# Modulation weights as the stationary operand, group norm and filter interleaved behind a scan, and sine stages ahead of it

**Profile.** One profiled execution on the slowest core, in us unless ns is written; L12 is line 12 of the kernel. 1 busy time (PEld: TensorE's weight loads), 2 busy tenths in 40 slices (PEclk: granted clock), 3 DMA queues, 4 the chain that ended last, 5 costly groups with the idle time before them and its releaser, 6 DMA issues.

```text
span 2309.8 us, 30916 instructions
## 1 busy us (share of the span) xinstructions
PE 2015.3 (87%) x13189; PEld 1704.7 (74%) x13189; DVE 1136.7 (49%) x1458; ACT 757.7 (33%) x918; POOL 106.6 (5%) x161
## 2 busy tenths in 40 slices
PE   6789989986779997888988867789999999999996
PEld 2766656664669986666766646688989989899895
DVE  1645443435665546445434456644545445454454
ACT  1332222223234434222222331333433334344332
POOL 3011001000020000101001000000000000000000
PEclk9889998897989998699898979799999999999998
DMA  8403332242155553122222321435555555556552
GB/s 270 148 25 111 111 111 91 92 137 84 37 162 187 189 188 104 57 74 84 64 93 92 122 62 51 132 108 193 166 190 174 174 193 172 176 171 191 179 168 82
DMA packets 247417, 301.27 MB, mean 130 GB/s; under 512 B 8427, under 2 KB 224080, under 8 KB 247152
## 3 DMA queue, kind: packets, MB, share of 16 engines
q1 hardware_dynamic: 240112, 286.28, 38.9%
q0 software_dynamic: 4192, 11.28, 1.6%
q10 hardware_dynamic: 2976, 1.73, 0.3%
HBM read 297.69 MB, written 1.57 MB: 130 GB/s over the span
## 4 chain that ended last, share of the span: by engine, by line
PE 77%; DVE 13%; ACT 5%; issue 4%; DMA 1%; ACTq 0%; DVEq 0%; SPq 0%
PE PS L662 13%; PE PS L663 12%; PE PS L664 12%; PE PS L705 6%; PE PS L975 5%; PE PS L976 5%; PE PS L977 5%; PE PS L830 2%; DVE WL L1363 2%; ACT WH L1086 2%; PE PS L780 2%; PE PS L827 2%; PE PS L848 1%; DVE WL L1372 1%; DMA WRING<-in_w_ada 1%
## 5 line engine op out<-in xcount | busy, mean ns | idle before, releaser
L662 PE MATMUL PS<-HTH,WH 128*128 128x256 f32 x2448 | 724.0, 296 | 90.4 <-DVE WL L1372 38.0
L1363 DVE TENSOR_TENSOR WL<-WRING,WH 128x2048 fp32r<-128x2048 f32 (+1 forms) x213 | 460.3, 2162 | 529.9 <-ACT WH L1086 528.0
L663 PE MATMUL PS<-HTL,WH 128*128 128x256 f32 x2448 | 706.8, 289 | 0.0
L664 PE MATMUL PS<-HTH,WL 128*128 128x256 f32 x2448 | 706.2, 288 | 0.0
L1086 ACT ACTIVATE WH<-WRING 128x2048 fp32r<-128x2048 f32 (+1 forms) x213 | 385.8, 1811 | 686.0 <-PE PS L664 438.9
L662 PEld LDWEIGHTS PS<-HTH,WH 128*128 128x128 f32 x2448 | 480.9, 196 | 112.1 <-issue 77.9
L663 PEld LDWEIGHTS PS<-HTL,WH 128*128 128x128 f32 x2448 | 482.2, 197 | 0.7
L664 PEld LDWEIGHTS PS<-HTH,WL 128*128 128x128 f32 x2448 | 481.4, 197 | 0.0
L705 PE MATMUL PS<-WRING,CONDT 128*2 128x256 f32 x768 | 198.4, 392 | 6.7 <-DMA WRING<-in_w_ada 5.6
L975 PE MATMUL PS<-WH,AH 128*128 128x512 f32 x440 | 171.9, 391 | 13.6 <-DVE WL L1363 13.6
L977 PE MATMUL PS<-WL,AH 128*128 128x512 f32 x440 | 171.3, 389 | 0.0
(11 more groups left out here) (318 smaller groups left out, 2175.3 us busy)
## 6 DMA issues: line engine op xcount, KB each, us to landing
WRING<-in_exp_w_in SPq DMA_DIRECT2D x80, 1024.0 KB, 5.4
WRING<-in_w_ada SPq DMA_DIRECT2D x48, 1024.0 KB, 5.3
WRING<-in_w_in SPq DMA_DIRECT2D x42, 1024.0 KB, 5.6
WRING<-in_exp_w_out SPq DMA_DIRECT2D x40, 1024.0 KB, 5.0
WRING<-in_ffn_w_in SPq DMA_DIRECT2D x22, 1024.0 KB, 5.1
WRING<-in_ffn_w_out SPq DMA_DIRECT2D x11, 1024.0 KB, 5.0
WRING<-in_w_o SPq DMA_DIRECT2D x8, 1024.0 KB, 5.0
WRING<-in_exp_w_in SPq DMA_DIRECT2D x16, 512.0 KB, 3.8
```

What stands on the lines that cost most here:

```text
L662: mm(out, h[:, kb, c], hi[:, kb, :], start=kb == 0, stop=False)
L663: mm(out, h[:, kb, c], lo[:, kb, :], start=False, stop=False)
L664: last = mm(out, s[:, kb, c], hi[:, kb, :], start=False, stop=kb == k - 1)
L1363: tt(WL[:, m % 2, 0:k * w], WRING[:, n % RING, 0:k * w], WH[:, m % 2, 0:k * w].bitcast(F32), ALU.subtract)\
```

**Timings so far.**

| | before |
|---|---|
| time, median of 3 runs | 2322.9 us (2321.09 to 2323.04) |
| profiled execution, its own time | 2311.55 us |
| its span | 2309.8 us |
| granted TensorE clock, mean | 0.917 |
| TensorE busy | 2015.3 us (87%) |
| VectorE busy | 1136.7 us (49%) |
| ScalarE busy | 757.7 us (33%) |
| GpSimd busy | 106.6 us (5%) |
| chain that ended last | TensorE 77%, VectorE 13%, ScalarE 5%, issue 4%, DMA 1% |
| w_ada product (L705), 768 records | 198.4 us busy |

**Computes.**

```python
mod = silu(cond) @ w_ada[l] + b_ada[l]            # cond: 2 rows of 1024; w_ada[l]: 1024 x 6144
shift1, scale1, gate1, shift2, scale2, gate2 = split(mod, 6)
p = (x * (1 + scale1) + shift1) @ w_in[l]          # parts for the scan, the convolution and two gates
y0, y1 = wkv_scan(forward), wkv_scan(backward)     # 8 heads of 64
y32 = y0 + y1                                      # group norm over each head
y_n = (y32 - mean) * rsqrt(var + GN_EPS) * gn_w + gn_b
y_a = (y_n + bonus) * (sigmoid(g_low) @ g2)
hid = sin(feats @ f1 + fb1)                        # feats: 128 x 33, hid: 128 x 64
hid = sin(hid @ f2 + fb2)
kf = rfft(window * (hid @ f3))                     # filters, by products with a DFT matrix
y_b = two convolutions with kf, each times a gate
x = ln(a * x + gate1 * ((sig(g_a) * (y_a @ w_pa) + sig(g_b) * (y_b @ w_pb)) @ w_o))
x = ln(a * x + gate2 * ffn(x * (1 + scale2) + shift2))   # dense in layer 0, 8 experts in layer 1
```

**Change tried.** The w_ada product has its operands exchanged: 128x128 blocks of w_ada are loaded as weights, and the two condition columns are streamed. Its result is in columns at once, so `line` and `turn` and the split form of the condition go. Behind the scan, the four quarters of the filter item (two products, two spectra) stand between the parts of the group norm, and the barrier between them is gone; buffers and PSUM banks are placed anew for it. The two sine stages stand between the first w_in tiles of the layer.

```diff
 def schedule():
     for j in range(ADA_HEAD):
-        sched.append(("ada", 0, j, 0, 2))
-        sched += [("turn", 0, j - 1), ("col", 0, j - 1)] if j else [("bias",)]
-        sched += [("ada", 0, j, 1, 2), ("row", 0, j)]
-    sched += [("turn", 0, ADA_HEAD - 1), ("col", 0, ADA_HEAD - 1), ("consts",), ("params", 0), ("barrier",)]
+        sched += [("ada", 0, j, 0, 1), ("row", 0, j)]
+        sched += [] if j else [("bias",)]
+        sched.append(("col", 0, j))
+    sched += [("consts",), ("params", 0), ("barrier",)]
...
-        sched += [("in", l, i) for i in range(5)] + [("keys", l), ("in", l, 5), ("key_norms", l), ("in", l, 6)]
+        sched += [("in", l, i) for i in range(3)] + [("sine", l, 0), ("in", l, 3), ("in", l, 4)]
+        sched += [("keys", l), ("sine", l, 1), ("in", l, 5), ("key_norms", l), ("in", l, 6)]
...
-                after = [(1, ("line", m, i)), (3, ("turn", m, i)), (5, ("col", m, i))]
+                after = [(2, ("col", m, i))]
...
-        sched += [("barrier",), ("gn", l, 0), rest[0][0], ("gn", l, 1), rest[0][1], rest[1][0], ("gn", l, 2), rest[1][1],
-                  rest[2][0], ("sines", l), rest[2][1]]
-        sched += [("barrier",), ("filter", l), ("conv", l, 0), ("conv", l, 1)]
+        sched += [("barrier",), ("gn", l, 0), ("filter", l, 0), ("gn", l, 1), rest[0][0], ("filter", l, 1), ("gn", l, 2), rest[0][1],
+                  ("filter", l, 2), rest[1][0], ("gn", l, 3), rest[1][1], ("filter", l, 3), rest[2][0], ("gn", l, 4), rest[2][1],
+                  ("turn_z", l)]
+        sched += [("conv", l, 0), ("conv", l, 1)]
...
 # TensorE: ada
-                if split(n):
-                    h, s = tile_view(WH, split_no[n] % 2, n), tile_view(WL, split_no[n] % 2, n)
-                else:
-                    w = tile_view(WRING, n % RING, n)
-                for kb in range(KB * part // parts, KB * (part + 1) // parts):
-                    if split(n):
...
-                    else:
-                        last = mm(PS[0:2, bank_of[n], 0:256], CONDT[:, kb::8], w[:, kb, :], start=kb == 0, stop=kb == KB - 1)
+                w = tile_view(WRING, n % RING, n)
+                work = [(b, kb) for b in range(2) for kb in range(KB)]
+                for b, kb in work[len(work) * part // parts:len(work) * (part + 1) // parts]:
+                    last = mm(PS[:, bank_of[n], 2 * b:2 * b + 2], w[:, kb, b * P:(b + 1) * P], CONDT[:, kb::8],
+                              start=kb == 0, stop=kb == KB - 1)
...
 # TensorE: filter, in quarters (0 and 1: products, 2 and 3: spectra)
+                    if part == 0:
+                        pe.wait_ge(f3_in, 32 * (l + 1))
+                        pe.wait_ge(ev("sines_done"), 2 * l + 2)
+                    else:
+                        pe.wait_ge(ev("gn_eps"), l + 1)
+                    for q in range(2):
+                        last = mm(PS[:, (4 if part == 0 else 2) + q, :], HD1[:, 1, :], F3[:, 2 * part + q, :], start=True, stop=True)
...
 # ScalarE: the gate of the group norm is copied out of PSUM, the spectra are copied in two parts
+                    fn(GATE[:, :, :].rearrange("p (a b) t -> p a (b t)", a=2), PS[:, 6:8, :], ACT.Copy).then_inc(ev("gate_copied"), 1)
...
+                    fn(KF[:, o, 0:2, :], PS[:, first:first + 2, :], ACT.Copy).then_inc(ev("kf"), 1)
+                    fn(KF[:, o, 2, :], PS[:, third, :], ACT.Copy).then_inc(ev("kf"), 1)
...
 # VectorE: col
-                dve.wait_ge(ev("ada_turn"), l * ADA + j + 1)
+                dve.wait_ge(tile_done, n + 1)
```

More of the change, by code:

```diff
@@ L284, in build @@
         CONDT = sb("CONDT", [P, 16])
-        CONDS = sb("CONDS", [P, KB, 4], F32R)
-        ADAR = sb("ADAR", [4, 2, 256])
         A2 = sb("A2", [P, DR])
@@ L291, in build @@
         FB = sb("FB", [HID, 2])
+        HD1 = sb("HD1", [HID, 2, T])
+        HDT = sb("HDT", [HID, 2, T])
         RW_ = sb("RW_", [P, KB, NE])
@@ L348, in build @@
         S0P = lane(6144, "S0P", [P, 2, HD])
-        TMP = at(15872, "TMP", [P, 4, TOK])
-        TMP2 = at(16896, "TMP2", [P, 4, TOK])
-        TMP3 = at(17920, "TMP3", [P, 4, TOK])
+        TMP = at(19968, "TMP", [P, 4, TOK])
+        TMP2 = at(20992, "TMP2", [P, 4, TOK])
+        TMP3 = at(18944, "TMP3", [P, 4, TOK])
         YAH = at(22016, "YAH", [P, 4, TOK], F32R)
         YAL = at(23040, "YAL", [P, 4, TOK], F32R)
+        GATE = at(23040, "GATE", [P, 4, TOK])
         F3 = at(25088, "F3", [HID, 4, DR])
-        HS = at(2048, "HS", [P, 4, DR])
+        HS = at(0, "HS", [P, 4, DR])
         CT1 = at(2048, "CT1", [P, G, DR])
@@ L361, in build @@
         YBL = at(6144, "YBL", [P, 4, TOK], F32R)
-        HD1 = at(24576, "HD1", [HID, 2, T])
-        HDT = at(24832, "HDT", [HID, 2, T])
         MGT = at(7680, "MGT", [P, 2, TOK])
@@ L885, in gn @@
                 if part == 0:
-                    head_sums(YT, 1, 2).then_inc(ev("gn_ps"), 1)
+                    head_sums(YT, 1, 2).then_inc(ev("gn_mean"), 1)
                     for b in range(4):
@@ L889, in gn @@
                                   start=True, stop=True)
-                    last.then_inc(ev("gn_ps"), 1)
+                    last.then_inc(ev("gn_gate"), 1)
                 elif part == 1:
                     pe.wait_ge(ev("gn_sq"), l + 1)
-                    head_sums(TMP, 1, 4).then_inc(ev("gn_ps"), 1)
-                else:
[L895 to L909, removed]
-                turn_z(l, 0)
[L911 to L916, removed]
+                    head_sums(TMP, 1, 2).then_inc(ev("gn_var"), 1)
+                elif part == 2:
+                    pe.wait_ge(ev("gate_copied"), l + 1)
+                    pe.wait_ge(ev("rk_prod"), l + 1)
+                    head_sums(TMP3, 0, 6).then_inc(ev("gn_bonus"), 1)
@@ new lines, in sine, with filt @@
+            def sine(l, part):
+                if part == 0:
+                    mm(PS[0:HID, 6, 0:T], F1[:, :], FEATS[:, :], start=True, stop=True).then_inc(ev("sines_ps"), 1)
+                else:
+                    pe.wait_ge(ev("sines_done"), 2 * l + 1)
+                    mm(PS[0:HID, 7, 0:T], F2[:, :], HD1[:, 0, :], start=True, stop=True).then_inc(ev("sines_ps"), 1)
+            def filt(l, part):
+                if part in (0, 1):
+                    if part == 0:
+                        pe.wait_ge(f3_in, 32 * (l + 1))
+                        pe.wait_ge(ev("sines_done"), 2 * l + 2)
+                    else:
+                        pe.wait_ge(ev("gn_eps"), l + 1)
+                    for q in range(2):
+                        last = mm(PS[:, (4 if part == 0 else 2) + q, :], HD1[:, 1, :], F3[:, 2 * part + q, :], start=True, stop=True)
+                    last.then_inc(ev("filt_ps"), 1)
+                else:
+                    o = part - 2
+                    first, third = ((4, 6), (2, 7))[o]
+                    pe.wait_ge(ev("filt"), 2 * l + o + 1)
+                    if o == 0:
+                        pe.wait_ge(ev("bonus_read"), l + 1)
+                    mm(PS[:, first, :], DFT[:, 0, :], HS[:, 2 * o, :], start=True, stop=True)
+                    mm(PS[:, first + 1, :], DFT[:, 1, :], HS[:, 2 * o, :], start=True, stop=True)
+                    mm(PS[:, third, :], DFT[:, 2, :], HS[:, 2 * o + 1, :], start=True, stop=True)\
+                        .then_inc(ev("spec_ps"), 1)
@@ L918, in turn_z, with first_turn @@
+            def first_turn(l):
+                pe.wait_ge(act_read, read_no[number["in", l, 21, 0]])
+                turn_z(l, 0)
             def turn_z(l, o):
@@ L931, in conv @@
                 else:
-                    pe.wait_ge(ev("kf"), 2 * l + 2)
+                    pe.wait_ge(ev("kf"), 4 * l + 4)
                 for g in range(G):
@@ L948, in merge @@
                 if i == 0:
+                    pe.wait_ge(ev("ya_lo"), l + 1)
                     pe.wait_ge(ev("yb_lo"), 2 * l + 2)
@@ L1063, in _ @@
                     product(number["in", a[0], a[1], 0], HTH, HTL, a[2], a[3])
-                elif what in ("gates", "resid", "z", "affine", "later", "row", "line", "mix", "split", "col", "keys", "values"):
+                elif what in ("gates", "resid", "z", "affine", "later", "row", "mix", "split", "col", "keys", "values"):
                     pass
                 else:
-                    {"cond": cond, "bias": bias, "consts": consts, "params": params, "ada": ada, "key_norms": key_norms, "turn": turn, "ht": ht, "wprep": wprep, "scan": scan,
-                     "gn": gn, "sines": sines, "ht_done": ht_done, "filter": filt, "conv": conv, "merge": merge, "o": out_proj, "router": router}[what](*a)
+                    {"cond": cond, "bias": bias, "consts": consts, "params": params, "ada": ada, "key_norms": key_norms, "ht": ht, "wprep": wprep, "scan": scan,
+                     "gn": gn, "sine": sine, "ht_done": ht_done, "filter": filt, "turn_z": first_turn, "conv": conv, "merge": merge, "o": out_proj, "router": router}[what](*a)
         @block.scalar
@@ L1113, in cond @@
                 act.sem_inc(ev("cond_silu"), 1)
```

(103 more changed lines are left out.)

**Forecast.** TensorE was taken to bound the kernel where the change acts, except between scan and convolution. Head +14, scans +4 and -24 behind the scans sum to -6, so 2317 us, range 2288 to 2362.

**Outcome.** Run time went up by 5.6%.

The kernel became slower: 2451.4 us median of four runs (2437.2 to 2462.92) against 2321.99 us (2317.5 to 2323.04), a ratio of 1.0558 with a 95% interval of 1.0483 to 1.0633. The kernel before is given by the median of four runs here, and the trace of the kernel after is of the fastest of its four, 14 us under their median.

A forecast was written before the change was run, and what follows sets the result against it.

The forecast's parts named there:

- +14 us in the head: Head: six w_ada tiles in a row stay at the lower clock, +18, less some 4 of waits for rows and turns.
- +4 in the scans: Scan stages: 40 tiles gain about 8 us; tiles at the lower clock lose as much or a little more.
- -24 behind them: Behind both scans: 15 us a layer from overlap, less about 3 for sines in the stage before, -12 a layer.
- the router's narrow products: Router: 8-column products 0.21 us apart, clock 0.50 with TensorE busy throughout; taken as the sign that the head stays low.
- one in eight tiles' worth low: Scans: if one in eight of the 40 tiles' worth runs at the lower clock, the loss equals or slightly exceeds the gain.
- strongest way to be slower: Scans: narrow products let the clock fall; half of 40 tiles take 3.4 us more, +68, perhaps +50 with slack, about 2360.
- price of 0.3 to 0.4 us a tile: w_ada product: at full clock a tile gains at most this much; at the lower clock it loses about 3 us.
- The overlap of group norm and filter: Behind the scan: reciprocal (6.56 us) and filter product (7.21 us) overlap, sines leave, one barrier goes; 15 us a layer.
- the sines ahead: Stage before each scan: the sines moved there cost about 3 us a layer, taken off the gain behind the scan.

**Why the prediction was wrong.**

**The main cause.** The forecast was 2317 us, with 2362 as the top of its range: +14 us in the head, +4 in the scans, -24 behind them. The change is 5.6% slower because its w_ada product streams two columns for each loaded block, and with it TensorE's clock fell to 1.2 GHz even while the engine was busy. With 128 columns streamed in place of two, of which two are used, and all else as in the change, the kernel took 2274.75 us instead of 2451.4 (0.9815 instead of 1.0558 of the kernel before), and the clock in layer 0's scan stage was 0.93 instead of 0.66.

**The head was right.** The forecast took the head to stay at the lower clock, for +14 us, from the router's narrow products, which stood 0.21 us apart and never raised the clock. Measured: +15.7 us, with w_ada records 0.214 us apart. The six tiles in a row, from which it was worked out, took 41.1 us where they had taken 27.1 with their waits for rows and turns, 14.0 more. With 128 columns in the scans and two in the head alone, the kernel took 16.25 us more than with 128 everywhere.

**The scans were the step that failed.** The forecast said that "the wide products and scan products between should hold the clock most of the time", with one in eight tiles' worth low, for +4 us. It was +81.4 and +43.2 us, +124.6 in all. Of the w_ada records 493 of 768 ran at the lower clock in layer 0's scan stage and 302 of 512 in layer 1's, by the trace's clock at the start of each: six in ten, not one in eight. The scan's own products, which go on between the pieces, did not hold the clock up. In the kernel before, the clock read 1.00 in three windows of 5 us with w_ada as the fill (4.88 to 5.00 us busy), but there the w_ada product itself streamed 256 columns; the forecast gave the scan's products the credit for a clock that the w_ada product had kept up.

**What else ran slow.** The forecast priced mainly the w_ada pieces themselves. In layer 0's scan stage TensorE's busy time rose by 87.5 us (328.96 to 416.49), while it idled 6.1 us less. Of the rise, 41.1 is the w_ada product (96.24 and 6.90 for the turning before, 144.23 after); the other 46.4 is all the rest, scan products and w_in tiles that did the same work with more of it at the lower clock. The change against its form with 128 columns, which has the same records, says it more sharply: 105.3 us more busy in this stage, of which 40.4 is the w_ada product (103.79 to 144.23) and 64.8 everything else. Neighbouring records overlap a little, so these splits are good to some us. The forecast did name this mechanism as its strongest way to be slower, with half of the 40 tiles low, for about 2360 us, but priced it too small twice over: more of the tiles were low, and everything beside them paid as much or more. (By its own price of 0.3 to 0.4 us a tile, the gain of the 40 tiles at full clock would have been 12 to 16 us and not 8; beside +124.6 this does not matter.)

**Behind the scans, about right, with some luck.** The overlap of group norm and filter was put at 15 us a layer, less 3 for the sines ahead, 24 in all. The stretches behind the scans shrank by 13.2 us each, and the stages with the sines grew by 1.0 and 0.9 us, 24.5 less in all: the overlap was put some 2 us a layer too high and the sines 2 too high, and the two cancel. No row gave the price of the sines. Part of the overlap is not had, since the first filter product now waits for the load of its weights (9.35 us on the chain of waits in layer 0, 10.34 in layer 1), and the forecast had no such term; before, the load was issued at 515.5 us, took 10.6, and had landed long before the product at 558.78. With the old w_ada product put back and the rest of the change kept, the kernel took 2308.66 us against 2314.74, 6 us or by the ratio 11 less, not 24. Its trace has the gain behind the scans (24 us) and loses 10.8 us of it in the unchanged code from the router on and 6.7 in the scan stages.

**What stays open.** From the router on the code is the same in all kernels, and it took 823.8 us before, 831.5 with the change, 834.6 with the old product put back, 833.5 with 128 columns streamed, and 825.1 with 128 in the scans and two in the head. There, 25 us of wide products hold 214 records before and 210 or 211 with the change, at a granted clock of 1.00 in both, and the same 5381 records keep TensorE busy for 770.81 and 778.97 us, which is as much as the difference. The same stretch varies by more between the other three, so the 7.7 us of this stretch are not put down to the change; why the pace differs at the same recorded clock stays open, and it blurs a comparison of two traces by 1% or so. Nor was it taken apart why the exchanged product, when its clock holds, made the scan stages 19.3 and 9.4 us shorter than before (351.2 and 343.4 us): the copies and turns are gone, but the turns' records alone, 6.90 and 4.80 us, do not make it up. Against the old product in the same new order the gain is larger, 25.6 and 9.8 us in the scan stages and 33.9 us by the medians (2274.75 against 2308.66), so the exchange itself, at a clock that holds, is worth more than the new order.

**What to carry to other kernels.**

Exchanging operands so that the wide matrix is loaded and a few columns are streamed can look free: at the same clock, records with two columns and with 128 stood equally far apart here. But with two columns the clock did not hold, the distance nearly doubled from 0.113 to 0.214 us a record, and the other products between the pieces slowed with it. Where such a product is wanted, look at the clock in the stretch, or at the distance of records where no change of clock is recorded, rather than at busy time; and try streaming the same columns repeated, which cost nothing visible here and, together with the new order behind the scans, brought the kernel to 1.9% under its time before the change.

**What the runs showed of the hardware that was not expected.**

- TensorE ran at 1.2 GHz for 41 us of unbroken narrow products (192 records of 128x2, 0.214 us apart), and in scan windows with 5.00 of 5.00 us busy. The same 192 records with 128 columns ran at 2.4 GHz, 0.113 us apart.
- The distance of full float32 records with 128x128 weights did not depend on the columns, between 2 and 128: at the higher clock 0.11 us with 2 (8 records in 0.88 us) and 0.113 with 128; at the lower clock 25 records in 5 us with either.
- The clock stayed at 0.50 for 10 us after the last w_ada record of a stretch (315.6 to 325.6 us of the kernel after), with TensorE busy throughout on other products.
- The clock reads 1.00 for the head of the kernel after (0 to 76.9 us), while its records stand at the distance of the lower clock.
